# The second level's additions to the inverses as ScalarE copies, and a pair's outputs one task later

### What does this kernel compute?

```python
kb = kc * bc[..., None]
a_mat = jnp.where(strict, jnp.einsum('nbhik,nbhjk->nbhij', kb, kc) * dec, 0.0)
eye = jnp.eye(GDN_CHUNK, dtype=a_mat.dtype)
t_mat = lax.linalg.triangular_solve(eye + a_mat, jnp.broadcast_to(eye, a_mat.shape),
                                    left_side=True, lower=True)
u = t_mat @ (vc * bc[..., None])
w = t_mat @ (kb * eg)
...
s_fin, o = lax.scan(step, s0, (u, w, qk, q_dec, k_dec, g_last))
```

### What does the change do?

The additions of the second level (11 of 25) leave DVE. P and Q hold zeros in the two 64x64 blocks off the diagonal until then, and the product is to be added only there, so ScalarE writes the negated product straight into those two blocks, for all four heads: two copies for each product, in partitions 0 to 63 and 64 to 127. The semaphore of the updates is split in two, one for each level. A pair's outputs are issued on DVE one task later: after the following task's update and the mask N of the task after it.

```diff
+        def wait_updated(eng, t, ways=2):
+
+            lev = LEVEL_TASKS[t][1]
+            before = sum(e[1] == lev for e in LEVEL_TASKS[:t])
+            eng.wait_ge(sm["upd_full" if lev == LAST_LEV else "upd_half"], 2 * before + ways)
...
-                need(pe, sm["upd"], 2 * (t - 2))
+                if t >= 3:
+                    wait_updated(pe, t - 3)
...
+            def last_blocks(t):
+                q, _ = LEVEL_TASKS[t]
+                for way, to in ((0, P_of(q)), (1, h3(q_of(q)))):
+                    if way == 0 and not both_ways(t):
+                        continue
+                    act.wait_ge(sm["pq_mm"], 2 * t + 1 + way)
+                    for r in (0, 64):
+                        rows, c = slice(r, r + 64), slice(64 - r, P - r)
+                        op = A(to[rows, :, c], h3(ps[:, bank_at(t) + way, :])[rows, :, c], ACT.Copy, scale=-1.0)
+                    op.then_inc(sm["upd_full"], 1 if both_ways(t) else 2)
+
+            for t in range(N_TASKS):
+                if LEVEL_TASKS[t][1] == LAST_LEV:
+                    last_blocks(t)
...
             def level_update(t):
                 q, lev = LEVEL_TASKS[t]
-                if both_ways(t):
-                    dve.wait_ge(sm["pq_mm"], 2 * t + 1)
-                    V.tensor_tensor(P_of(q), P_of(q), h3(ps[:, bank_at(t), :]), ALU.subtract
-                                    ).then_inc(sm["upd"], 1)
+                if lev == LAST_LEV:
+                    return
+                dve.wait_ge(sm["pq_mm"], 2 * t + 1)
+                V.tensor_tensor(P_of(q), P_of(q), h3(ps[:, bank_at(t), :]), ALU.subtract
+                                ).then_inc(sm["upd_half"], 1)
                 dve.wait_ge(sm["pq_mm"], 2 * t + 2)
                 V.tensor_tensor(q_of(q), q_of(q), ps[:, bank_at(t) + 1, :], ALU.subtract
-                                ).then_inc(sm["upd"], 1 if both_ways(t) else 2)
+                                ).then_inc(sm["upd_half"], 1)
 
             level_n(1)
             level_xs(0)
@@ -1949,8 +1972,12 @@
                 level_update(t)
                 if t + 2 < N_TASKS:
                     level_n(t + 2)
-                q, lev = LEVEL_TASKS[t]
-                if lev == LAST_LEV and JOBS[q][0] == "pair":
+
+                for q, at in OUT:
+                    if at == t - 1:
+                        inverses_out(q)
+            for q, at in OUT:
+                if at == N_TASKS - 1:
                     inverses_out(q)
...
-                    pool.wait_ge(sm["upd"], 2 * task(q, 0) + 1)
+                    wait_updated(pool, task(q, 0), 1)
```

More of the change, by code:

```diff
@@ L339, in lanes_out @@
             return sum(len(lanes_of(q)) for q in outs_to(t))
-        LAST_UPD = 2 * N_TASKS
+        def wait_updated(eng, t, ways=2):
+            lev = LEVEL_TASKS[t][1]
+            before = sum(e[1] == lev for e in LEVEL_TASKS[:t])
+            eng.wait_ge(sm["upd_full" if lev == LAST_LEV else "upd_half"], 2 * before + ways)
         ALL_OUT = sum(len(lanes_of(q)) for q, _ in OUT)
@@ L447, in hybrid_block @@
             fin_done pad_done gt_d gt_a gb_mm pre_mm ex_done e_done pool_w act_w at_done
-            qk_done cleared blk_in blk_step q_blk_done p_blk_done q_placed p_placed m_done n_pool n_dve x_mm xs_done pq_mm upd u_mul u_add
+            qk_done cleared blk_in blk_step q_blk_done p_blk_done q_placed p_placed m_done n_pool n_dve x_mm xs_done pq_mm upd_half upd_full u_mul u_add
             s_init um_done sg_done mf_done x_ready y_ready ks_mm qs_mm r_done tr4_mm vs_done vn_done
@@ L1143, in project_attention @@
                 project_out(range(H, KD))
-            pe.wait_ge(sm["upd"], LAST_UPD)
+            wait_updated(pe, task(NJ - 1, 0))
+            wait_updated(pe, task(NJ - 1, LAST_LEV))
             pe.wait_ge(sm["u_add"], ALL_OUT)
@@ L1834, in inverses_out @@
                 b = slot_of(t)
-                dve.wait_ge(sm["upd"], 2 * (t + 1))
+                wait_updated(dve, t)
                 for d, c in enumerate(JOBS[q][1:]):
@@ L1915, in level_n @@
                 if lev > 0:
-                    dve.wait_ge(sm["upd"], 2 * (task(q, 0) + 1))
+                    wait_updated(dve, task(q, 0))
                 else:
@@ L2253, in _ @@
                 if lev > 0:
-                    pool.wait_ge(sm["upd"], 2 * task(q, 0) + 2)
+                    wait_updated(pool, task(q, 0))
                 G.tensor_tensor(b["N"], h3(q_of(q)), mask, ALU.mult).then_inc(sm["n_pool"], 1)
@@ L2258, in _ @@
                     place_inverses(q)
-            pool.wait_ge(sm["upd"], LAST_UPD)
+            wait_updated(pool, task(NJ - 1, 0))
+            wait_updated(pool, task(NJ - 1, LAST_LEV))
             pool.wait_ge(sm["u_add"], ALL_OUT)
```

### What did one profiled run look like?

How to read it: one execution, slowest core, us unless ns; L and a number is a source line. 1 busy time by engine, 2 the same in 40 slices (tenths; PEclk the granted TensorE clock), 3 DMA queues, 4 the chain that set the end, 5 groups by cost and what they waited for, 6 DMA issues and landing times. The chain is left out here.

```text
span 632.8 us, 6614 instructions; the slowest of 8 cores (628.4 to 632.8 us)
## 1 busy us (share of the span) xinstructions
PE 532.2 (84%) x2532; PEld 360.0 (57%) x2532; DVE 331.6 (52%) x609; ACT 194.2 (31%) x353; POOL 169.0 (27%) x138
## 2 busy tenths in 40 slices
PE   0497999789998869999499999975966999979895
PEld 0452556335644435545288965575955667747762
DVE  0643001314447283666534669973995455577762
ACT  2734105100433552342328631122000334233321
POOL 0000002100013030330006324997774441221300
PEclk9998999999999799999889999986997999989999
DMA  8997733202102020011505022048100020210100
GB/s 238 330 322 238 262 94 100 66 1 66 46 21 66 1 67 24 10 33 34 179 21 183 2 87 80 0 134 271 62 1 0 2 67 1 99 69 33 34 1 34
DMA packets 9871, 53.49 MB, mean 85 GB/s; under 512 B 1104, under 2 KB 1488, under 8 KB 8304
## 3 DMA queue, kind: packets, MB, share of 16 engines
q1 hardware_dynamic: 9840, 53.07, 26.2%
HBM read 47.30 MB, written 5.77 MB: 84 GB/s over the span
## 5 line engine op out<-in xcount | busy, mean ns | idle before, releaser
L745 PE MATMUL ps<-arena 128*128 128x512 f32 (+4 forms) x640 | 202.2, 473 | 3.4 <-DVE arena L1566 2.1
L745 PEld LDWEIGHTS ps<-arena 128*128 128x128 f32 x640 | 110.1, 193 | 85.7 <-issue 75.8
L1781 DVE SCALAR_TENSOR_TENSOR arena<-arena,cols 128x1312 f32<-128x1312 f32 (+1 forms) x48 | 61.9, 1290 | 1.7
L733 PE MATMUL ps<-const,arena 128*128 128x128 f32 (+1 forms) x88 | 15.8, 340 | 24.8 <-DVE arena L1524 22.9
L927 PE MATMUL ps<-arena 128*128 128x256 f32 x160 | 36.2, 380 | 0.0
L937 PE MATMUL ps<-arena 128*128 128x512 f32 (+1 forms) x96 | 35.2, 523 | 0.0
L1746 DVE TENSOR_TENSOR arena<-ps,cols 128x2 f32<-128x2 f32 x8 | 1.3, 159 | 62.4 <-PE ps L745 62.4
L927 PEld LDWEIGHTS ps<-arena 128*128 128x128 f32 x160 | 29.9, 192 | 3.7
L2288 POOL TENSOR_TENSOR arena<-arena,gates 128x512 f32<-128x512 f32 x11 | 14.7, 1337 | 57.5 <-DVE arena L1964 55.1
L986 PE MATMUL ps<-arena 128*128 128x128 f32 x112 | 18.2, 313 | 14.0 <-POOL arena L2250 14.0
L733 PEld LDWEIGHTS ps<-const,arena 128*128 128x128 f32 (+1 forms) x88 | 13.6, 178 | 27.4 <-issue 26.7
(11 more groups left out here) (283 smaller groups left out, 962.9 us busy)
## 6 DMA issues: line engine op xcount, KB each, us to landing
arena<-in_w_in SPq DMA_DIRECT2D x30, 512.0 KB, 4.4
arena<-in_ada_w SPq DMA_DIRECT2D x6, 2048.0 KB, 25.3
arena<-in_x SPq DMA_DIRECT2D x9, 512.0 KB, 10.3
arena<-in_w_out SPq DMA_DIRECT2D x8, 512.0 KB, 5.5
k_spill<-arena SPq DMA_DIRECT2D x1, 2560.0 KB, 10.6
v_spill<-arena SPq DMA_DIRECT2D x1, 2560.0 KB, 9.7
arena<-k_spill SPq DMA_DIRECT2D x1, 2560.0 KB, 11.5
arena<-v_spill SPq DMA_DIRECT2D x1, 2560.0 KB, 19.6
```

Of the source, the lines that this page charges most:

```text
L733: last = nc.tensor.transpose(ps[:, 4 + q % 4, at:at + r], xin[0:r, t, k * P:(k + 1) * P], ident[0:r, 0:r])
L745: last = nc.tensor.matmul(ps[:, 3 * parity + bank, at:at + w], w_ring[:, i % W_RING, k * P:(k + 1) * P], hT[:, k, s:s + w], start=(k == 0) ...
L1781: op = V.scalar_tensor_tensor(out=dst[:, 0:n], in0=src[:, j:j + n], scalar=wj, in1=dst[:, 0:n], op0=ALU.mult, op1=ALU.add)
```

### How long did it take before?

| what | value |
|---|---|
| timed, median of 3 runs | 662.37 us (638.38 to 676.01) |
| the profiled execution's own time, and its span | 634.35 us, 632.8 us |
| PE, DVE, ACT, POOL busy in the span | 84%, 52%, 31%, 27% |
| first mask of the levels (POOL L2250) to the first product behind them (PE L1153) | 431.69 to 488.29 us |
| DVE additions of the levels: L1938 (into P), L1941 (into Q), 128x512 | x11 at 678 ns, x14 at 679 ns |
| DVE masks of X (L1931), 128x512 | x14 at 683 ns |
| a pair's DVE outputs, the first three pairs | 456.39, 464.43 and 473.46 us |
| ACT busy from 440 to 488 us | 0.00 us |

### Did it help?

Change in run time: +1.6%.

The kernel took 664.21 us (median of 5 runs, 647.45 to 673.6), beside 638.38 us (median of 5, 636.14 to 676.01) for the kernel before. The ratio is 1.016, with a 95% interval of 1.0115 to 1.0205: slower by about 10 us (0.016 x 638.4 = 10.2). That it is slower is clear; whether by more than 2% is not, since the interval ends just above. In some runs of every kernel one die or both had a lower clock and the time was some 15 to 70 us longer; the ratios leave those runs out, plain medians don't, and where too few others were left for a ratio the traces are compared.

The account below looks back on a forecast made before the run. TensorE was taken to bound the inverse levels until 459 us, DVE from 464 us, then a new chain of waits. Later outputs +3.5 us and lower clock +3.5 us on 662.4 us gave 669 us, range 642 to 684 us.

Parts of the forecast that it names:

- starting point: Whole kernel: the time before the change was taken as 662.4 us, and the forecast increase was added to it.
- sum: Whole kernel: +3.5 us for later outputs and +3.5 us for lower clock, +7 us in all, landing on the end.
- the four additions taken off DVE by then: Inverse levels before 459 us: TensorE is busy for all 19.00 us, so removing these 4 of 11 additions buys nothing.
- the new ring: Inverse levels: outputs wait behind the next task's update, so pairs follow each other at 12.2 us, against 8.9 us before.
- The strongest case for the other side: Inverse levels: waits hide behind spare time, DVE's saved updates after 456 us count some 4 us, hence 658 us; no separate chance.
- the 2% that had the greatest chance: Whole kernel: a time within 2% of the kernel before, chance 0.78; faster by more 0.05, slower by more 0.17.
- a low clock after 479 us: Last gap of the levels before the change: TensorE's granted clock taken as 0.66 from 479 us, 0.207 us a matmul.
- the clock's term: Longer gaps in the levels: slower TensorE on 24 matmuls costs 2.2 us, twice 4.4 us, counted as 3.5 us.
- The ring's own loss: Inverse levels: outputs come 6.9 us later, about 3.4 us comes back at the end, leaving +3.5 us.
- one turn of the ring: Inverse levels: the second pair's outputs come 3.3 us later on top of the first pair's 3.6 us, +6.9 us.
- what came back from there to the end of the stage: End of the levels: the last two tasks' updates no longer queue on DVE and the last gap shrinks, about 3.4 us.
- The period: Inverse levels: one pair's outputs follow the other's by 12.2 us, including N 1.29 us and outputs 4 x 0.89 us.

### Why was the prediction right in its mechanism and wrong in its starting point and its sum?

**The main cause.** The kernel became slower by a ratio of 1.016, some 10 us. Moving a pair's outputs behind the next task's update closed a ring of waits: outputs, GpSimd's join, mask M, first product, the preceding task's second products, update, N, next outputs. A pair followed the other every 8.0 and 9.0 us before, and every 13.1 and 13.5 us after. With this move alone, and all additions left on DVE, the kernel took 665.49 us beside 659.62 us for the kernel before on the same chip; the stage of the levels, from GpSimd's first mask to the first value projection, took 62.7 us (61.2 us with the whole change, 53.2 us before), and the pairs were 13.4 and 13.6 us apart. With ScalarE's copies alone, the outputs left in their place, it took 53.1 us, and the kernel 653.81 us beside 654.69 us for the kernel before in the same comparison.

**What held.** The forecast was that TensorE sets the pace up to 459 us, so that the four additions taken off DVE by then buy nothing; that behind it the new ring, and no longer DVE, sets the pace; and that the clock falls in the longer gaps. TensorE was busy for all of 19 us in the same stretch after the change, and behind it DVE's load fell from 14.89 us in 15 to under half, with the kernel slower. The strongest case for the other side, that the ring hides in spare time and some 4 us of saved additions count, did not occur. Even without the ring they bought nothing: with ScalarE's copies alone the outputs and N took 3.3 us longer in all, some of them running beside GpSimd's masks at up to 1.75 us each in place of 0.74, and DVE waited 3.0 us for the copies.

**The first step that failed is the starting point.** The sum was laid on 662.4 us, the median of three runs that spread from 638 to 676 us, although the profiled execution had taken 634.35 us. Over five runs that median is 638.4 us; from there the same sum gives 645 us, where the two fastest runs after the change took 647.45 and 648.13 us. As a step from 638.4 us the forecast 669 us is three times the change that was measured. That the median of after, 664.21 us, comes near 669 us and lies inside 642 to 684 us is therefore luck. So is the 1.6% within the 2% that had the greatest chance, as far as it rests on this base.

The rows of before were also read on the slowest core, core 5, alone. The same window of core 0 of the kernel before, and then of core 5 (granted clock third from the end):

```profile
479.00:485.00 6.00, 3.81 (x32) 3.62 (x32) 4.55 (x7) 0.00 (x0) 3.65 (x3) 1.00 0.00 0
```

```profile
479.00:485.00 6.00, 5.79 (x27) 5.80 (x28) 2.35 (x4) 0.00 (x0) 3.05 (x3) 0.50 0.00 0
```

TensorE had waited 3.45 us ahead of this window on both, as on all eight cores, and the clock was 1.00 on one and 0.50 on the other. So the prediction took a low clock after 479 us as given in the kernel before, although five of eight cores had none, and 56.6 us for a stage of 53.2. Against the three cores that had it, stage and tail (from the value projection to the end) grew by 4.9 us only, and not by 9.9.

**The second step that failed is the clock's term.** It was worked out as 4.4 us and counted as 3.5 without a reason, in the stage alone. In the stage it cost 4.0 us, near enough: 61.2 us, against 57.2 us with spare products on TensorE in the gaps, which kept the clock at 1.00. But TensorE also came into the value projection at the low clock, after a gap of 3.35 us, and the tail grew from 142.9 to 144.8 us, 1.9 us that the sum did not have at all.

**The ring's own loss** was forecast as 3.5 us and was 4.0 us (57.2 - 53.2), but its parts were off and nearly cancelled, which is luck too. The first pair was to come 3.6 us later and came 3.0 us later (466.78 - 439.86 = 26.9 us into the stage, against 456.17 - 432.25 = 23.9 on core 0 of before):

```profile
456.17 1.09 DVE L1839 SCALAR_TENSOR_TENSOR arena<-arena,cols,const 128x512 f32<-128x512 f32 x1
```

The sum then counted one turn of the ring, 3.3 us, up to the second pair. There were two turns. At full clock the third pair came 8.3 us later than before (49.24 against 40.98 us into the stage, core 0 of each), where the sum had 6.9 us in all; what came back from there to the end of the stage was 4.3 us and not 3.4. The period was put at 12.2 us, and with the spare products it was 11.0 and 11.4 us: N took 0.69 us and not 1.29 in the turn that the timeline shows, and the four outputs 2.65 us from the first one's start to the next mask of X (476.40 to 479.05 us) and not 3.5, with no GpSimd work beside them.

Together: 4.0 for the ring, 4.0 for the clock in the stage and 1.9 in the tail make 9.9 us, against +7. With the gaps filled, the whole change took 1.0035 of the time before and not 1.016. Not all of this is shown to be the filling's work: the tail was then 141.1 to 141.4 us on seven cores, some 1.7 us below the kernel before, as a clock of 0.91 some 60 to 80 us behind the stage became 1.00. But one core had the same tail of 141.2 us with ScalarE's copies alone and nothing filled, so the cause of this part stays open.

The Trainium skill, TensorE: Matmul & The Clock Gate, section "HAM oscillation — how this bites in real kernels", describes work in bursts with waits between them, where each burst begins at the low clock and pays again. The traces agree: behind the gaps of 5.3 us the first product took 2.07 or 2.08 us on all eight cores, and 1.16 us once the gap was filled up to 0.86 us.

### What carries over to other kernels?

When an instruction moves to a later place in an engine's queue, follow what it releases round through every other queue until it comes back: work that is issued "one task later" is free only if nothing in the new place ahead of it waits, by any path, for it. Taking work off a busy engine and moving the place of its releases are two changes, to be tried one by one: here the first gained nothing and the second lost 10 us. Before a step of 7 us is laid on a median whose runs spread over 38 us, compare that median with the profiled execution's own time. A new gap on TensorE costs more than its length: price the products behind it at the low clock, in the next stage too, and read all cores for whether the old gap already paid it.

### What did the runs show of the hardware?

The same 3.45 us gap left TensorE at full clock on five cores and at the low one on three (1.00 and 0.50 to 0.58 between 479 and 485 us), so the length of a gap alone did not decide. The three were the cores on which the clock had also risen later at the start of the stage: on core 5 it was 0.50 in the first 8 us and 0.95 in the next 10, on core 0 it was 0.54 and 1.00, and the first pair came at 24.7 and 23.9 us into the stage. In the second trace of the kernel with ScalarE's copies alone the gap was 3.23 us, and the two cores that ran low behind it were again the ones whose first pair came later (24.6 against 23.8 us). Why the two go together is open. Behind the gaps of 5.3 us the clock was low on all eight, and with the outputs ahead of the update it was low behind one of 2.91 us too (core 0).

With f32, one call of a 128x128 product is two instructions and 0.23 us at full clock (4.63 us for 20 calls, 40 instructions, and 9.10 us for 40 calls).

DVE's masked output of 128x512 took 0.74 us with GpSimd idle and 1.15 to 1.75 us beside its masks: over the stage the seven outputs of each kind took 7.5 and 7.2 us with the copies alone, against 6.2 and 6.2 us before, beside the wait for the copies (3.0 us). The mask of GpSimd was slower beside them as well, 1.71 us in place of 1.26. The Trainium skill, SBUF — State Buffer, section "SBUF: two separate sides", says that a DVE operation with two inputs in SBUF and a GpSimd operation that reads SBUF shut each other out of a shared port. The 1.75 and 1.71 us agree with that in kind, both being longer together than alone.
